# Seven-product block steps in the MLP down phases: five of eight steps instead of four, and four bank buffers instead of six

## The chip, the cores and the metric

The kernel runs on one NeuronCore of one Trainium2 chip. The metric is the device time of one launch in microseconds, the median of several runs. All matmuls work on fp32 data that is split into two fp32r parts.

## The reference, cut to what matters

A sequence of 256 tokens of width 2048 passes two transformer-like blocks. Each ends in an MLP:

```python
h = rms_norm(x, norm_mlp_g[l])
x = x + jnp.square(jax.nn.relu(h @ w_mlp_up[l])) @ w_mlp_down[l]        # first block
u = rmsnorm(x, g_mlp) @ w_up
return x + jnp.square(jax.nn.relu(u)) @ w_down                          # second block
```

w_up is 2048x8192, w_down 8192x2048. The change touches the product with w_down alone. The attention, recurrent and convolution branches before the MLPs are left as they are.

## The kernel before, in words

**Stream and slots.** All weights come from one HBM stream of 938 chunks, 128x1024 f32 (512 KB) each, in the order of use. Chunk c lives in slot c mod 4 of three buffers: `raw` (as loaded), `whi` (ScalarE's rounded copy, L648) and `wlo` (VectorE's remainder, raw minus whi, L1182). SyncE issues the load of chunk c only when `wlo` of chunk c-4 is done (L529). ScalarE and VectorE prepare chunk c+4 at the point of their programs where TensorE uses chunk c (`prep`, LEAD = 4); ScalarE may overwrite a slot of `whi` once TensorE has finished the chunk in it (`mm_done`).

**MLP.** Per layer the hidden width is cut into 4 groups (`FF_GROUPS`). A group has 32 chunks of "up" (16 hidden tiles, two chunks each, L2012 and L2015), then 32 chunks of "down". The down part has two halves (phases q = 0 and 1) of 16 chunks, each for 1024 output columns. A phase is 8 steps of a pair of chunks (256 hidden rows).

**Ordinary step** (`chunk_tok`, L2051 to L2053): 2 chunks x 2 token halves x 2 hidden tiles x 3 matmuls = 24 matmuls of 512 columns.

**Block step** (`block_step`, L2070 to L2072): a Strassen-Winograd scheme on 2x2 blocks: 7 products x 3 = 21 matmuls. It needs sums of the four weight blocks of its pair, which VectorE makes in `weight_sums` (L1201 a 128x1024 operation, L1203 and L1205 of 128x512, each waiting for the one before), ScalarE rounds (`sums_hi`, L652, 128x1536), and VectorE completes (`sums_lo`, L1187, 128x1536). `weight_sums` stands ahead of the first `wlo` of the pair and waits until both chunks of the pair have landed, and until its own `sums_lo` of the step before is through, as `sums` is a single buffer. Two products use the weights' first chunk, two the second, and the last three (from `pG` on) wait for `sums_lo`. It also needs sums of the hidden tiles (`mixed_tiles`), made in the up part.

**Which steps.** `BLOCK_STEPS` names the hidden pairs done as block steps (0 to 3 of 8), `BLOCK_ORDER` the order of the eight: 4, 0, 1, 5, 2, 6, 3, 7. So block steps stand at places 1, 2, 4 and 6. There are 13 phases with block steps: both halves of layer 0's groups 0 to 2 and of layer 1's groups 0 to 2, and the first half of layer 1's group 3.

**End of a phase.** At its last two chunks (t = 14 and 15) the four banks of shared products are copied by ScalarE (group 0, `drain_parts`) or added by VectorE (other groups, `part_sums`, L1532), and the four banks that hold columns are copied by ScalarE into `drain` buffers (L851), used round robin over `NDRAIN`; GpSimd adds each to X by a DMA (L591). A drain buffer is reused once that DMA has landed.

Of the kernel before, what the change touches and what calls it, by code (L numbers as in the profile page):

```python
# [24 lines left out]
F32 = mybir.dt.float32  # L25
F32R = mybir.dt.float32r
I32 = mybir.dt.int32
ALU = mybir.AluOpType
ACT = mybir.ActivationFunctionType
# [3 lines left out]
P = 128  # L33
# [42 lines left out]
COLS = 512  # L76
# [25 lines left out]

BLOCK_GROUPS = [(0, 0), (0, 1), (0, 2), (1, 0), (1, 1), (1, 2), (1, 3)]
SECOND_GROUPS = BLOCK_GROUPS[:-1]
N_BLOCK = 4
LATE_OUT = 2
NDRAIN = 6
DRAINS = 8 * 3
BLOCK_ORDER = ((4, 0, 1, 5, 2, 6, 3, 7), (4, 0, 1, 5, 2, 6, 3, 7))
BLOCK_STEPS = ((0, 1, 2, 3), (0, 1, 2, 3))  # L110
BLOCK_PHASES = []
BLOCK_CHUNKS = {}
BLOCK_COUNT = 0
# [186 lines left out]
def program(nc, x, x_rows, stream, gates, gateb, finalb, params, consts, onehot, table, bias_scratch, out):  # L300
    with ExitStack() as ctx:
# [5 lines left out]
        def sb(name, words, dt=F32, at=None):  # L307
            off = place[0] if at is None else at
            t = nc.alloc_sbuf_tensor_at(name, [P, words], dt, offset=off)
            if at is None:  # L310
                place[0] = off + (4 * words + 31) // 32 * 32
                assert place[0] <= top, (name, place[0], top)
            return t[:, :], off
# [14 lines left out]
        br_f, at_br = sb("branches", 12288, F32R)  # L328
# [33 lines left out]
        wk_f, at_wk = sb("wk", 9 * T)  # L362
        wk = wk_f.rearrange("p (k t) -> p k t", t=T)
        tsm = sb("tsm", 48)[0]
        drain = [sb(f"drain{k}", COLS)[0] for k in range(3)]
        ssq = tsm[:, 0:16].rearrange("p (s h n) -> p s h n", s=2, h=2)
        ss = tsm[:, 16:20].rearrange("p (s h) -> p s h", s=2)
        tv, ty, tw = tsm[:, 20:22], tsm[:, 22:24], tsm[:, 24:26]
# [74 lines left out]
        f = take("f", 16).rearrange("p (k h) -> p k h", h=2)  # L443
# [7 lines left out]
        crow = take("crow", T)  # L451
        rg = take("rg", 8)[:, 0:4].rearrange("p (g h) -> p g h", h=2)

        drain += [sb(f"drain{k}", COLS, F32, at=at_br + 4 * COLS * (k - 3))[0] for k in range(3, NDRAIN)]
        sums_hi = sb("sums_hi", 6 * COLS, F32R, at=at_br + 12 * COLS)[0].rearrange("p (k c) -> p k c", k=2)
        sums_lo = sb("sums_lo", 6 * COLS, F32R, at=at_br + 36 * COLS)[0].rearrange("p (k c) -> p k c", k=2)
        mixed_hi = sb("mixed_hi", N_BLOCK * COLS, F32R, at=at_br + 60 * COLS)[0].rearrange("p (k c) -> p k c", c=COLS)
        mixed_lo = sb("mixed_lo", 4 * COLS, F32R, at=at_br + (60 + 4 * N_BLOCK) * COLS)[0].rearrange("p (k c) -> p k c", c=COLS)
        mixed_lo = [mixed_lo[:, k, :] for k in range(4)]
        take = under(at_gth, 6 * T)  # L460
        even, mixed = take("even", T), take("mixed", COLS)
        take = under(at_wk, 9 * T)
# [170 lines left out]
        def _(act):  # L633
# [230 lines left out]
            def mlp(b, a, i0, layer, stage, gain, before):  # L864
                for g in range(FF_GROUPS):
                    p = block_group(layer, g)

                    def up(m):
                        n = m.plus(64 * layer + 16 * g)
                        c, e = m.times(2).plus(b + 64 * g), m.plus(a + 16 * g)  # L870
                        first = g == 0 and m.base == 0 and not m.terms
                        if first:
                            square_x(before, NG - 1, 8 + 24 * layer)
                            norm_hi(stage, NG - 1, gain)
                        prep(c)
                        act.wait_ge(s.mm_done, c.value(2))
                        if n.least() > 0:
                            act.wait_ge(s.up_dve, n.times(2).value())
                        apart(act)
                        A(t1, acc[e.mod(2)][:, T:2 * T], ACT.Copy).then_inc(s.up_copied, 1)  # L880
                        prep(c.plus(1))
                        act.wait_ge(s.up_dve, n.times(2).value(2))
                        apart(act)
                        part = block_tile(p, m)
                        A(tile(b_hi, m), even if part == 0 else t2, ACT.Copy).then_inc(s.hid_hi, 1)
                        if part == 1:
                            act.wait_ge(s.mixed_made, N_BLOCK * p + m.base // 2 + 1)
                            A(mixed_hi[:, m.base // 2, :], mixed, ACT.Copy).then_inc(s.mixed_hi, 1)

                    def down_pair(q):  # L890
                        c, i = b + 64 * g + 32 + 16 * q, i0 + 4 * g + 2 * q

                        def column(e, h):
                            drain_bank(tbanks(At(i + e), True)[h], rsq[:, h:h + 1], s.t_evac)

                        for t in range(16):
                            if t == 14 and not g:
                                drain_parts(layer, g, q)
                            if t == 14 and not q:
                                act.wait_ge(s.rb_ready, 4 if layer else 2)  # L900
                                act.wait_ge(s.t_evac, 2 * i)
                            if t >= 14:
                                act.wait_ge(s.t_half, i + t - 13)
                                column(t - 14, 0)
                                act.wait_ge(s.mm_done, c + t + 1)
                                column(t - 14, 1)
                            prep(At(c + t))

                    def down(n, last):
                        c, i = At(b + 64 * g + 32 + 8 * n), i0 + 4 * g + n  # L910
                        for j in range(8):
                            if last and layer == 0 and n and j in (0, 1):
                                square_x(i - 1, n - 1, 16, j, s.x2_done if j else None)
                            prep(c.plus(j))
                            if last and layer == 0 and n and j == 2:
                                norm_hi(2, n - 1, "g_mix2")
                        if last and layer == 1 and n >= LATE_OUT:
                            if n == LATE_OUT and p is not None:
                                act.wait_ge(s.m_added, 16)
                            for r in range(n if n > LATE_OUT else 0, n + 1):  # L920
                                for h in range(2):
                                    act.wait_ge(s.t_evac, 2 * (i - n + r) + h + 1)
                                    act.dma_start(out[:, h, COLS * r:COLS * r + COLS], X[:, h, COLS * r:COLS * r + COLS])\
                                        .then_inc(s.out_landed, 16)

                    fixed = 2 if p is None else 2 * N_BLOCK
                    for m in range(fixed):
                        up(At(m))
                    with act.Fori(fixed // 2, 8 if p is None else 7) as j:
                        up(At(0, (j, 2)))  # L930
                        up(At(1, (j, 2)))
                    if p is not None:
                        up(At(14))
                        up(At(15))
                    if (layer, g) in SECOND_GROUPS:
                        down_pair(0)
                        down_pair(1)
                    else:
                        for n in range(NG):
                            down(n, g == FF_GROUPS - 1)  # L940
# [226 lines left out]
        def _(dve):  # L1167
# [340 lines left out]
            def mixed_tiles(j, k, tiles):  # L1508

                a11, a21, a12, a22 = even[:, 0:P], even[:, P:T], t2[:, 0:P], t2[:, P:T]  # L1510
                s1, s2, s3, s4 = (mixed[:, P * e:P * e + P] for e in range(4))
                dve.wait_ge(s.up_dve, 2 * tiles)
                if k:
                    dve.wait_ge(s.mixed_ready, k)
                TT(s1, a21, a22, ADD).then_inc(s.mixed_step, 1)
                TT(s3, a11, a21, SUB).then_inc(s.mixed_step, 1)
                dve.wait_ge(s.mixed_step, 3 * k + 2)
                TT(s2, s1, a11, SUB).then_inc(s.mixed_step, 1)
                dve.wait_ge(s.mixed_step, 3 * k + 3)
                TT(s4, a12, s2, SUB).then_inc(s.mixed_made, 1)  # L1520
                dve.wait_ge(s.mixed_hi, k + 1)
                TT(mixed_lo[j], mixed, mixed_hi[:, j, :].bitcast(F32), SUB).then_inc(s.mixed_ready, 1)

            def part_sums(layer, g, q, banks):

# [31 lines left out]
            def mlp(b, a, i0, layer, stage, gain):  # L1557
                for g in range(FF_GROUPS):
# [61 lines left out]
                    fixed = 2 if p is None else 2 * N_BLOCK  # L1620
                    ends = g == FF_GROUPS - 1
                    if ends:
                        fixed = 8
                    done = 2 * (i0 + 4 * g)
                    for m in range(fixed):
                        up(At(m))
# [372 lines left out]
        def _(pe):  # L1999
# [58 lines left out]
            def block_step(c, j, i, g, layer, q):  # L2058
# [1 line left out]
                slot, k, p, r = c % NSLOT, BLOCK_CHUNKS[c][0], block_group(layer, g), phase(layer, g, q)  # L2060
                first, end_parts = j == BLOCK_STEPS[q][0], j == BLOCK_STEPS[q][-1]
                d1, d2, d4 = ([w[:, k % 2, COLS * e:COLS * e + COLS] for w in (sums_hi, sums_lo)] for e in range(3))
                s1, s2, s3, s4 = ([w[:, P * e:P * e + P] for w in (mixed_hi[:, j, :], mixed_lo[j])] for e in range(4))
                a = lambda r, h: [b_w[:, 2 * j + r, T * w + P * h:T * w + P * h + P] for w in range(2)]
                w = lambda e, r: [x[:, slot + e, COLS * r:COLS * r + COLS] for x in (whi, wlo)]
                c11, c21 = tbanks(At(i), True)
# [539 lines left out]
```

## Time and profile before

| | before |
|---|---|
| median of 3 runs | 2645.36 us (2644.7 to 2646.39) |
| profiled execution | 2646.3 us, its span 2644.6 us |
| TensorE (PE) busy | 2637.4 us, 13466 matmuls |
| weight loads (PEld) busy | 2231.5 us |
| VectorE (DVE) busy | 1969.4 us |
| ScalarE (ACT) busy | 1406.1 us |
| GpSimd (POOL) busy | 71.9 us |
| granted TensorE clock | 1.000 |
| HBM | 198 GB/s mean |

Matmuls are pipelined, so one's duration (389 ns) is longer than the distance to the next. The distance between the starts of weight loads is what TensorE's time is made of.

### The profile page before, as it was taken

The numbers are of one execution on the slowest core, as the hardware profiler recorded it, in microseconds if no ns is written. First come the engines' busy times: TensorE is split into PE (matmuls) and PEld (weight loads), VectorE is DVE, ScalarE is ACT, GpSimd is POOL, SyncE is SP. The second block draws the span as 40 slices with busy tenths as digits, with TensorE's granted clock in tenths as the row PEclk, the third lists the DMA queues.
The fourth block names the chain that finished last, engine by engine and source line by source line (L and its number), as shares of the span: only waits on it lengthen the run. The fifth ranks groups of instructions, "written<-read, shape, count | busy, mean of one in ns | idle before, by whom it ended". The sixth has DMA issues, their size and how long they took to land.

```text
span 2644.6 us, 39687 instructions
## 1 busy us (share of the span) xinstructions
PE 2637.4 (100%) x13466; PEld 2231.5 (84%) x13466; DVE 1969.4 (74%) x2790; ACT 1406.1 (53%) x1935; POOL 71.9 (3%) x112
## 2 busy tenths in 40 slices
PE   9999999999999999999999999999999999999999
PEld 7888888888888888888888888888788888888887
DVE  6687876555555787797797577878787878879886
ACT  6455555444444556555555455456555655555553
POOL 0100000000000001000000000000000000100000
PEclk9999999999999999999999999999999999999999
DMA  7655556666665558567576555545555675856665
GB/s 277 235 174 184 187 175 194 203 202 195 202 193 186 183 191 238 191 206 224 182 232 224 189 177 174 173 151 194 171 174 191 213 214 193 240 189 209 209 198 182
DMA packets 148634, 523.64 MB, mean 198 GB/s; under 512 B 16903, under 2 KB 17208, under 8 KB 148377
## 3 DMA queue, kind: packets, MB, share of 16 engines
q1 hardware_dynamic: 136312, 493.86, 56.5%
q0 software_dynamic: 10752, 25.45, 4.3%
q10 hardware_dynamic: 1440, 2.62, 0.3%
q8 instruction: 79, 1.29, 0.2%
q14 instruction: 51, 0.41, 0.1%
HBM read 505.08 MB, written 4.21 MB: 193 GB/s over the span
## 4 chain that ended last, share of the span: by engine, by line
PE 60%; DVE 2%; DMA 1%; ACT 1%; issue 0%; SPq 0%; ACTq 0%; DVEq 0%
PE acc L2015 16%; PE acc L2012 8%; PE acc L2033 5%; PE acc L2030 2%; PE pO L2051 2%; PE pS L2051 1%; PE pO L2053 1%; PE pG L2053 1%; PE pO L2052 1%; PE pG L2051 1%; PE pG L2052 1%; PE pS L2053 1%; PE pT L2053 1%; PE pS L2052 1%; PE pT L2051 1%; PE pT L2052 1%
## 5 line engine op out<-in xcount | busy, mean ns | idle before, releaser
L1182 DVE TENSOR_TENSOR wlo<-raw,whi 128x1024 fp32r<-128x1024 f32 x938 | 1140.5, 1223 | 439.1 <-ACT whi L648 432.1
L648 ACT ACTIVATE whi<-raw 128x1024 fp32r<-128x1024 f32 x938 | 986.3, 1056 | 723.0 <-PE pT L2053 163.4
L2015 PE MATMUL acc<-a_w,whi 128*128 128x512 f32 x2944 | 935.8, 397 | 0.1
L2012 PEld LDWEIGHTS acc<-a_w,wlo 128*128 128x128 f32 x2944 | 553.1, 188 | 129.5
L2012 PE MATMUL acc<-a_w,wlo 128*128 128x256 f32 x2944 | 578.6, 278 | 0.0
L2015 PEld LDWEIGHTS acc<-a_w,whi 128*128 128x128 f32 x2944 | 451.5, 189 | 2.5 <-DVE a_w L1236 0.8
L2033 PE MATMUL acc<-a_w,whi 128*128 128x512 f32 x592 | 198.4, 404 | 0.0
L880 ACT ACTIVATE t<-acc 128x256 f32<-128x256 f32 x128 | 48.9, 382 | 169.5 <-PE acc L2015 169.4
L2030 PEld LDWEIGHTS acc<-a_w,wlo 128*128 128x128 f32 x592 | 111.4, 188 | 24.5
L2030 PE MATMUL acc<-a_w,wlo 128*128 128x256 f32 x592 | 116.8, 279 | 0.0
L1573 DVE TENSOR_TENSOR t<-acc,t 128x256 f32<-128x256 f32 x128 | 54.0, 422 | 74.4 <-ACT t L880 74.3
L2051 PE MATMUL acc<-whi,a_w 128*128 128x512 f32 x256 | 100.2, 391 | 0.0
L2053 PE MATMUL acc<-whi,a_w 128*128 128x512 f32 x256 | 99.6, 389 | 0.0
L2052 PE MATMUL acc<-wlo,a_w 128*128 128x512 f32 x256 | 99.6, 389 | 0.0
L1187 DVE TENSOR_TENSOR sums_lo<-raw,sums_hi 128x1536 fp32r<-128x1536 f32 x52 | 91.4, 1757 | 9.0 <-ACT sums_hi L652 9.0
L2033 PEld LDWEIGHTS acc<-a_w,whi 128*128 128x128 f32 x592 | 93.9, 189 | 2.3 <-issue 2.0
L2051 PE MATMUL pS<-whi,b_w 128*128 128x512 f32 x216 | 85.2, 395 | 0.0
L2053 PE MATMUL pS<-whi,b_w 128*128 128x512 f32 x216 | 84.1, 390 | 0.0
L2052 PE MATMUL pS<-wlo,b_w 128*128 128x512 f32 x216 | 84.1, 389 | 0.0
L2051 PE MATMUL pT<-whi,b_w 128*128 128x512 f32 x216 | 84.1, 389 | 0.0
L2053 PE MATMUL pT<-whi,b_w 128*128 128x512 f32 x216 | 84.1, 389 | 0.0
L2052 PE MATMUL pT<-wlo,b_w 128*128 128x512 f32 x216 | 84.0, 389 | 0.0
(496 smaller groups left out, 4039.3 us busy)
## 6 DMA issues: line engine op xcount, KB each, us to landing
raw<-stream SPq DMA_DIRECT2D x938, 512.0 KB, 3.6
X<-drain POOLq DMA_DIRECT2D x48, 256.0 KB, 6.0
gbias<-gateb POOLq DMA_DIRECT2D x12, 256.0 KB, 4.2
X<-x_rows POOLq DMA_DIRECT2D x4, 512.0 KB, 7.5
bias_scratch<-brow POOLq DMA_DIRECT2D x8, 256.0 KB, 5.6
q<-bias_scratch POOLq DMA_DIRECT2D x8, 256.0 KB, 3.9
out<-X ACTq DMA_DIRECT2D x8, 256.0 KB, 5.1
xF<-x SPq DMA_DIRECT2D x6, 256.0 KB, 6.6
```

The lines of the kernel that those rows point to most:

```text
L648: A(whi[:, slot, :], raw[:, slot, :], ACT.Copy).then_inc(s.hi_done, 1)
L880: A(t1, acc[e.mod(2)][:, T:2 * T], ACT.Copy).then_inc(s.up_copied, 1)
L1182: TT(wlo[:, slot, :], raw[:, slot, :], whi[:, slot, :].bitcast(F32), SUB).then_inc(s.lo_done, 1)
L1187: TT(sums_lo[:, k % 2, :], sums, sums_hi[:, k % 2, :].bitcast(F32), SUB).then_inc(s.sums_lo, 1)
L1573: TT(t1, acc[e.mod(2)][:, 0:T], t1, ADD).then_inc(s.evacuated, 1)
L2012: low = lambda: MM(ps[:, T * (k % 2):T * (k % 2) + T], wl, wide[:, k0 + k, 0:T], start=False, stop=False, skip_group_check=True)
L2015: last = MM(ps, wh, wide[:, k0 + k, :], start=start and k == 0, stop=not start and k == KC - 1, skip_group_check=True)
L2030: low = lambda: MM(ps[:, T * (k % 2):T * (k % 2) + T], wl, a_w[:, m, 0:T], start=False, stop=False, skip_group_check=True)
L2033: last = MM(ps, wh, a_w[:, m, :], start=half == 0 and k == 0, stop=half == 1 and k == KC - 1, skip_group_check=True)
L2051: MM(ps, hi, wh, start=first and k == 0, stop=False)
L2052: MM(ps, hi, wl, start=False, stop=False)
L2053: end = MM(ps, lo, wh, start=False, stop=last and k == 1)
```

## The change

Five of the eight steps of each of the 13 phases are block steps. The order becomes 5, 0, 1, 2, 6, 3, 4, 7, so the block steps stand at places 1, 2, 3, 5 and 6. The stream is laid out by the same tables. To make room for a fifth pair of `mixed` tiles, two of the six drain buffers go; the fifth tiles get storage of their own. VectorE's unrolled part of the up loop grows from 8 to 10 tiles where a group has block steps.

```diff
-N_BLOCK = 4
+N_BLOCK = 5
 LATE_OUT = 2
-NDRAIN = 6
+NDRAIN = 4
 DRAINS = 8 * 3
-BLOCK_ORDER = ((4, 0, 1, 5, 2, 6, 3, 7), (4, 0, 1, 5, 2, 6, 3, 7))
-BLOCK_STEPS = ((0, 1, 2, 3), (0, 1, 2, 3))
+BLOCK_ORDER = ((5, 0, 1, 2, 6, 3, 4, 7), (5, 0, 1, 2, 6, 3, 4, 7))
+BLOCK_STEPS = ((0, 1, 2, 3, 4), (0, 1, 2, 3, 4))
...
-        drain = [sb(f"drain{k}", COLS)[0] for k in range(3)]
+        drain = [sb("drain0", COLS)[0]]
+        mixed_hi4, mixed_lo4 = sb("mixed_hi4", COLS, F32R)[0], sb("mixed_lo4", COLS, F32R)[0]
...
-        drain += [sb(f"drain{k}", COLS, F32, at=at_br + 4 * COLS * (k - 3))[0] for k in range(3, NDRAIN)]
+        drain += [sb(f"drain{k}", COLS, F32, at=at_br + 4 * COLS * (k - 1))[0] for k in range(1, NDRAIN)]
...
-        mixed_hi = sb("mixed_hi", N_BLOCK * COLS, F32R, at=at_br + 60 * COLS)[0].rearrange("p (k c) -> p k c", c=COLS)
-        mixed_lo = sb("mixed_lo", 4 * COLS, F32R, at=at_br + (60 + 4 * N_BLOCK) * COLS)[0].rearrange("p (k c) -> p k c", c=COLS)
-        mixed_lo = [mixed_lo[:, k, :] for k in range(4)]
+        mixed_hi, mixed_lo = ([sb(f"mixed_{n}{k}", COLS, F32R, at=at_br + (at + 4 * k) * COLS)[0] for k in range(4)]
+                              for n, at in (("hi", 60), ("lo", 76)))
+        mixed_hi.append(mixed_hi4)
+        mixed_lo.append(mixed_lo4)
...
                     if ends:
-                        fixed = 8
+                        fixed = max(8, fixed)
```

The other edits write `mixed_hi[j]` where `mixed_hi[:, j, :]` stood.

## Rows read from the trace of the kernel before

**Rows 1.** The page: section 1 (busy us, share, instructions), section 4 (chain).

```profile
PE 2637.4 (100%) x13466; PEld 2231.5 (84%) x13466; DVE 1969.4 (74%) x2790; ACT 1406.1 (53%) x1935; POOL 71.9 (3%) x112
...
PE 60%; DVE 2%; DMA 1%; ACT 1%; issue 0%; SPq 0%; ACTq 0%; DVEq 0%
```

**Rows 2.** Waits of the weight loads: us in total, times, longest us.

```profile
PEld pG L2070 <- DVE sums_lo L1187: 2.0, 5, 0.5
```

**Rows 3.** Busy by window: two down phases, then the next up part.

```profile
963.00:1044.00 81.00, 80.89 (x358) 66.64 (x357) 71.46 (x66) 50.21 (x55) 3.49 (x4) 1.00 0.69 212
1044.00:1127.00 83.00, 83.00 (x476) 72.31 (x475) 58.97 (x92) 44.44 (x66) 3.45 (x4) 1.00 0.66 209
```

**Rows 4.** Timeline, PEld, layer 0 group 0, first phase: places 2 to 4.

```profile
973.81 0.19 PEld L2070 LDWEIGHTS pO<-whi,b_w 128*128 128x128 f32 x1
...
976.53 0.19 PEld L2070 LDWEIGHTS pG<-sums_hi,b_w 128*128 128x128 f32 x1
...
978.57 0.19 PEld L2051 LDWEIGHTS pO<-whi,b_w 128*128 128x128 f32 x1
...
984.01 0.19 PEld L2070 LDWEIGHTS pO<-whi,b_w 128*128 128x128 f32 x1
```

**Rows 5.** Timeline, DVE, the same phase.

```profile
969.16 1.22 DVE L1201 TENSOR_TENSOR raw<-raw 128x1024 f32<-128x1024 f32 x1
...
971.74 2.52 DVE L1182 TENSOR_TENSOR wlo<-raw,whi 128x1024 fp32r<-128x1024 f32 x2
974.42 1.76 DVE L1187 TENSOR_TENSOR sums_lo<-raw,sums_hi 128x1536 fp32r<-128x1536 f32 x1 [0.15 <-ACT sums_hi L652]
976.09 2.35 DVE L1182 TENSOR_TENSOR wlo<-raw,whi 128x1024 fp32r<-128x1024 f32 x2
978.67 1.23 DVE L1201 TENSOR_TENSOR raw<-raw 128x1024 f32<-128x1024 f32 x1 [0.23 <-issue]
...
981.27 2.52 DVE L1182 TENSOR_TENSOR wlo<-raw,whi 128x1024 fp32r<-128x1024 f32 x2
...
988.62 1.23 DVE L1201 TENSOR_TENSOR raw<-raw 128x1024 f32<-128x1024 f32 x1 [0.57 <-issue]
```

**Rows 6.** The chain in order of time: start, us, what.

```profile
974.43 4.01 DMA raw<-stream
...
1014.09 5.49 DMA raw<-stream
```

**Rows 7.** Timeline, DVE then PEld, layer 0 group 0, second phase.

```profile
1002.87 1.23 DVE L1201 TENSOR_TENSOR raw<-raw 128x1024 f32<-128x1024 f32 x1 [2.55 <-DMA raw<-stream]
...
1008.21 1.76 DVE L1187 TENSOR_TENSOR sums_lo<-raw,sums_hi 128x1536 fp32r<-128x1536 f32 x1 [0.22 <-ACT sums_hi L652]
...
1015.43 1.76 DVE L1187 TENSOR_TENSOR sums_lo<-raw,sums_hi 128x1536 fp32r<-128x1536 f32 x1 [0.22 <-ACT sums_hi L652]
...
1017.33 0.19 PEld L2070 LDWEIGHTS pG<-sums_hi,b_w 128*128 128x128 f32 x1
...
1028.06 0.19 PEld L2070 LDWEIGHTS pG<-sums_hi,b_w 128*128 128x128 f32 x1 [0.53 <-DVE sums_lo L1187]
```

**Rows 8.** Timeline, DVE then PEld, layer 0 group 1, second phase.

```profile
1171.75 1.28 DVE L1532 TENSOR_TENSOR part<-acc,part 128x512 f32<-128x512 f32 x2
1173.80 1.23 DVE L1201 TENSOR_TENSOR raw<-raw 128x1024 f32<-128x1024 f32 x1 [0.77 <-issue]
...
1179.87 1.75 DVE L1187 TENSOR_TENSOR sums_lo<-raw,sums_hi 128x1536 fp32r<-128x1536 f32 x1
...
1188.90 0.19 PEld L2070 LDWEIGHTS pG<-sums_hi,b_w 128*128 128x128 f32 x1 [0.37 <-DVE sums_lo L1187]
```

**Rows 9.** The page, section 5: instructions of one line, busy us, mean ns.

```profile
L1187 DVE TENSOR_TENSOR sums_lo<-raw,sums_hi 128x1536 fp32r<-128x1536 f32 x52 | 91.4, 1757 | 9.0 <-ACT sums_hi L652 9.0
```

**Rows 10.** The page, section 6: DMA issues, KB each, us to landing.

```profile
X<-drain POOLq DMA_DIRECT2D x48, 256.0 KB, 6.0
```

**Rows 11.** Timeline, PEld: the longest idle time after the start-up.

```profile
1785.77 0.31 PEld L2112 LDWEIGHTS pT<-cst,L 128*128 128x128 f32 x3 [1.08 <-DVE L L1312]
```

More of the change, by code:

```diff
@@ L887, in up @@
                             act.wait_ge(s.mixed_made, N_BLOCK * p + m.base // 2 + 1)
-                            A(mixed_hi[:, m.base // 2, :], mixed, ACT.Copy).then_inc(s.mixed_hi, 1)
+                            A(mixed_hi[m.base // 2], mixed, ACT.Copy).then_inc(s.mixed_hi, 1)
                     def down_pair(q):
@@ L1521, in mixed_tiles @@
                 dve.wait_ge(s.mixed_hi, k + 1)
-                TT(mixed_lo[j], mixed, mixed_hi[:, j, :].bitcast(F32), SUB).then_inc(s.mixed_ready, 1)
+                TT(mixed_lo[j], mixed, mixed_hi[j].bitcast(F32), SUB).then_inc(s.mixed_ready, 1)
             def part_sums(layer, g, q, banks):
@@ L2062, in block_step @@
                 d1, d2, d4 = ([w[:, k % 2, COLS * e:COLS * e + COLS] for w in (sums_hi, sums_lo)] for e in range(3))
-                s1, s2, s3, s4 = ([w[:, P * e:P * e + P] for w in (mixed_hi[:, j, :], mixed_lo[j])] for e in range(4))
+                s1, s2, s3, s4 = ([w[:, P * e:P * e + P] for w in (mixed_hi[j], mixed_lo[j])] for e in range(4))
                 a = lambda r, h: [b_w[:, 2 * j + r, T * w + P * h:T * w + P * h + P] for w in range(2)]
```

## The prediction

> **What bounds the kernel now.** I read the page first. PE is busy 2637.4 of 2644.6 us over 13466 matmuls, and the chain of waits is PE's almost throughout [rows 1]: only 7 us of the span are not covered by matmuls. The waits of the weight loads come next, since PE's own hidden slack shows there. The one entry for a block step is five waits for `sums_lo`, 2.0 us together [rows 2]. So today PE is the bound, but five times it is VectorE that arrives a little late, always in a down phase. That is the stretch to look at, by windows: in the 81 us of two down phases DVE is busy 71.46 us; in the up part that follows, 58.97 of 83 us [rows 3]. VectorE has 24 us to spare in the up part and 9.5 us in the down phases.
>
> The page Perfetto Trace Analysis of the Trainium skill, section Identifying the Most-Contended Engine, says that matmul busy time misleads, and that weight-load busy time is to be set against the occupancy of the other engines. In the down window that is 66.64 us (82%) against DVE's 71.46 us (88%) [rows 3]. By that reading VectorE is the most contended engine there; by matmul busy time PE is, and the change would be pure gain.
>
> **What the change removes.** 13 phases get one more block step, 65 instead of the 52 of [rows 9]. A block step takes PE 978.57 - 973.81 = 4.76 us, an ordinary one 984.01 - 978.57 = 5.44 us [rows 4], that is 0.227 us for each of 21 or 24 matmuls. Saved: 13 x 0.68 = 8.8 us.
>
> **What it adds on VectorE.** A block pair prepared back to back runs from L1201 at 969.16 to the end of `sums_lo` at 974.42 + 1.76 = 976.18, 7.02 us; its second `wlo` ends at 971.74 + 2.52 = 974.26, 5.10 us after L1201. An ordinary pair takes 2.35 us [rows 5]. When two block pairs follow each other, the second's L1201 waits for the first's `sums_lo`; the two ends lie 1017.19 - 1009.97 = 7.22 us apart [rows 7]. Five block pairs and three ordinary ones ask 5 x 7.2 + 3 x 2.35 = 43 us of VectorE, while PE would need 5 x 4.76 + 3 x 5.44 = 40.1 us. Before it was 38.2 against 40.8. VectorE becomes the slower of the two in each phase, and every 7.22 us that meets 4.76 us of PE costs 2.46 us of lead.
>
> How much lead is there? A block step needs `sums_lo` 2.72 us after its start (976.53 - 973.81) [rows 4]. At place 2 it was ready at 976.18 [rows 5]: 0.35 us early. Place 1 and 2 are unchanged, so now place by place, for a first phase:
>
> - Place 3 is now a block step. It is 2.46 - 0.35 = 2.1 us late. PE first waits for its first `wlo` (L1201 and the two small sums come ahead of it), then for `sums_lo`; together 2.1 us.
> - Place 4, ordinary: VectorE needs 2.35 us, PE 5.44 us. One would expect 3.1 us to be won back, but the next block pair's L1201 needs both its chunks landed, and the second one's load can start only when the second `wlo` of the pair two places earlier is done, as it has that slot. From that `wlo` to L1201: 978.67 - 974.26 = 4.41 us, and 988.62 - 983.79 = 4.83 us [rows 5], the DMA itself being 4.01 us of it [rows 6]. I take 4.6 us. So `sums_lo` of place 5 comes 5.10 + 4.6 + 0.02 = 9.7 us after that of place 3, PE wants it after 4.76 + 5.44 = 10.2 us: 0.5 us are won back, which is what remains of lead.
> - Place 6, block: 2.46 - 0.5 = 2.0 us late.
>
> A first phase loses 4.1 us; there are 7 of them: 28.7 us.
>
> A second phase starts with VectorE later than before. Count from T, the end of `sums_lo` at place 6. PE ends that step at T + 2.1, the last ordinary step at T + 7.5, the next phase's place 0 at T + 13.0, place 1 at T + 17.7, and wants `sums_lo` of place 2 at T + 20.5. VectorE does the last pair's `wlo` by T + 2.3; the pair of place 1 can start 4.6 us later, at T + 6.9. From L1201 to the end of `sums_lo` this pair took 1009.97 - 1002.87 = 7.1 us in group 0 [rows 7], and 1181.62 - 1173.80 = 7.8 us in group 1, where VectorE also adds the product banks, half of it before L1201, half behind it [rows 8]. Place 2 follows 7.2 us later: T + 21.2 or T + 21.9, so 0.7 or 1.4 us late. Place 3 then costs the full 2.46 (no lead left) and place 6 again 2.0: 5.2 us for the 2 phases in a group 0, 5.9 us for the 4 others, 34.0 us together. This replaces the waits that these places have now, 2.0 us [rows 2], with examples of 0.53 and 0.37 us in [rows 7, 8].
>
> **Costed at nothing.** The fifth mixed tile: five operations of VectorE and one of ScalarE per group, seven times, in the up part, which has 24 us free [rows 3]; five operations can't exceed twice the three of L1201 to L1205 (2.58 us in [rows 5]), so 5 us; without the cover 7 x 5 = 35 us. The four drain buffers: each phase fills four, and the next phase comes 40 us later, against 6.0 us to landing [rows 10]; if it weren't covered, ScalarE would wait up to 6 us in 12 phases. The DMA traffic and its order are the same. The unrolled tiles change no work. At the end of a phase pair VectorE enters the up part without its lead, but there it is the faster engine by 24 us in 83.
>
> **The sum.** -8.8 + 28.7 + 34.0 - 2.0 = +51.9 us. On the profiled execution (2646.3 us, 1.7 us over its span) that is 2698; on the median of 2645.36, 2697.3 us. Unknown sizes: the time from `wlo` to L1201. With 4.2 us instead of 4.6, and the second phases' place 2 only 0.3 us late, it is 13 x 0.4 + 6 x 0.9 = 11 us less. With 5.0 us (the DMA takes 5.49 us while drains are in flight [rows 6]), 13 x 0.4 + 6 x 1.1 = 12 us more. The likeliest case so runs from 2686 to 2709.
>
> **Rivals.**
> 1. *VectorE hides it.* What speaks for it: over the window it has 9.5 us idle, and the added work, 2 x (2.58 + 1.76) = 8.7 us by [rows 5], would just fit. The time would be 2645.4 - 8.8 = 2636.6 us: faster. Against it: the idle time is in pieces that loads impose, and the lead at place 2 is 0.35 us. It decides at a lead of 2.46 us at place 3.
> 2. *Only place 3 stalls.* If VectorE ran ahead freely over an ordinary step (3.1 us won back), places 6 and 2 would be in time: 13 x 2.3 - 8.8 - 2.0 = +19 us, 2664 us. For it: the slots might be freed earlier than I count. Against: [rows 5] show 4.41 and 4.83 us of waiting at just this place.
> 3. *The clock falls.* The granted clock is 1.00 in every window I read, with an idle time of 1.08 us at the longest [rows 3, 11]; here PE would idle about 2 us, twice in a phase. If the clock fell to 1.2 GHz for one ordinary step behind each of these 26 idle times, that is 26 x 5.44 = 141 us on top, 2838 us. No row shows a fall after such an idle time. The Trainium skill's page TensorE: Matmul & The Clock Gate, section A second HAM failure mode: psum-queue depth-cycling, tells of a kernel whose short idle times between groups of matmuls let the clock swing; this trace has five short waits in its block steps and stays at 1.00.
> 4. *The steps stay four.* The tables drive all engines alike, so a change without effect would mean 2645 us. I see no way to that.
>
> **How the numbers follow.** The main case 0.84, rival 1 0.03, rival 2 0.08, rival 3 0.04, rival 4 0.01. About 0.2% (5 us) can be told from no change here. Faster 0.03, within 0.2% 0.01, slower 0.96. For 8 in 10 I take the main case's bounds, widened downward towards rival 2: 2680 to 2710. The prediction is 2697 us.
>
> **What would show it.** Right: 65 `sums_lo`; PE busy near or below 2640 us in a longer span; waits of L2070's weight loads for `wlo` and `sums_lo` at places 3 and 6 of each phase and at place 2 of second phases, about 2 us each, 60 us in all; DVE idle in down windows only ahead of L1201. Wrong: the waits of place 6 missing (rival 2), or a granted clock under 1.00 (rival 3). If `sums_lo` of place 2 in a first phase comes later than 0.35 us ahead, the edit also disturbs the up part, which I excluded.

## The result

The changed kernel takes 2700.4 us (median of 6 runs, 2698.8 to 2702.7) against 2646.0 us for the kernel before on the same chip: a ratio of 1.0205 with a 95% interval from 1.0194 to 1.0216. It is 2% slower; 2697 us was forecast. The profiled execution has a span of 2698.5 us, 53.9 us over the one before.

The page of the changed kernel, section 1 (busy us, share of the span, instructions) and the lines of section 5 for `sums_lo` and L1203 (which was L1201 before; all lines behind it move by two):

```profile
PE 2646.3 (98%) x13427; PEld 2218.9 (82%) x13427; DVE 2037.9 (76%) x2877; ACT 1426.3 (53%) x1955; POOL 72.1 (3%) x112
...
L1189 DVE TENSOR_TENSOR sums_lo<-raw,sums_hi 128x1536 fp32r<-128x1536 f32 x65 | 114.2, 1757 | 11.9 <-ACT sums_hi L654 11.8
...
L1203 DVE TENSOR_TENSOR raw<-raw 128x1024 f32<-128x1024 f32 x65 | 79.5, 1224 | 17.5 <-issue 8.2
```

39 matmuls are gone (13466 to 13427), which is 13 x 3, and `sums_lo` runs 65 times where it ran 52 times [rows 9]. The change does what it says. VectorE has 68.5 us more work, but its share hardly moves (74% to 76%): over the whole kernel it looks idle a quarter of the time. PE lost its cover: busy 2646.3 of 2698.5 us, where 7 us were uncovered before [rows 1].

The waits of the weight loads of the changed kernel (us in total, times, longest) tell who is late:

```profile
PEld pO L2072 <- issue: 51.5, 32, 2.1
PEld pG L2072 <- DVE sums_lo L1189: 20.0, 33, 0.8
```

They stand where one line with 2.0 us stood [rows 2]. `pO` is the first product of a block step, which waits for the pair's first `wlo`; `pG` is the first that needs `sums_lo`. The rows of the loads name no engine for the first kind ("issue"); the rows of the matmuls behind them name VectorE's `wlo`:

```profile
PE pO L2072 <- DVE wlo L1184: 38.9, 32, 1.7
```

By window, two down phases of layer 0 group 0, then its next up part (columns as in [rows 3]):

```profile
963.00:1052.50 89.50, 83.41 (x357) 65.78 (x356) 79.60 (x73) 53.89 (x59) 4.56 (x6) 1.00 0.63 196
1052.50:1135.50 83.00, 83.00 (x478) 72.44 (x477) 61.47 (x98) 45.02 (x66) 2.45 (x3) 1.00 0.65 204
```

The down phases take 89.5 instead of some 81 us, the up part its 83 us as before, with 2.5 us more work on VectorE (1.8 us of it are the five operations of the fifth mixed tile, by their means in the trace). The whole loss lies in the down phases, and the granted clock stays at 1.00.

The first phase close by. Timeline of VectorE, places 2 to 6 of layer 0 group 0 in the changed kernel:

```profile
968.49 1.22 DVE L1203 TENSOR_TENSOR raw<-raw 128x1024 f32<-128x1024 f32 x1
...
973.75 1.76 DVE L1189 TENSOR_TENSOR sums_lo<-raw,sums_hi 128x1536 fp32r<-128x1536 f32 x1
975.64 1.23 DVE L1203 TENSOR_TENSOR raw<-raw 128x1024 f32<-128x1024 f32 x1
...
978.24 2.51 DVE L1184 TENSOR_TENSOR wlo<-raw,whi 128x1024 fp32r<-128x1024 f32 x2
980.97 1.76 DVE L1189 TENSOR_TENSOR sums_lo<-raw,sums_hi 128x1536 fp32r<-128x1536 f32 x1 [0.22 <-ACT sums_hi L654]
982.64 2.35 DVE L1184 TENSOR_TENSOR wlo<-raw,whi 128x1024 fp32r<-128x1024 f32 x2
984.92 1.23 DVE L1203 TENSOR_TENSOR raw<-raw 128x1024 f32<-128x1024 f32 x1
...
990.26 1.76 DVE L1189 TENSOR_TENSOR sums_lo<-raw,sums_hi 128x1536 fp32r<-128x1536 f32 x1 [0.22 <-ACT sums_hi L654]
992.16 1.23 DVE L1203 TENSOR_TENSOR raw<-raw 128x1024 f32<-128x1024 f32 x1
```

and, of TensorE's weight loads in the same phase, the first of place 2, then those that waited:

```profile
973.23 0.19 PEld L2072 LDWEIGHTS pO<-whi,b_w 128*128 128x128 f32 x1
...
979.57 0.19 PEld L2072 LDWEIGHTS pO<-whi,b_w 128*128 128x128 f32 x1 [1.62 <-issue]
982.78 0.19 PEld L2072 LDWEIGHTS pG<-sums_hi,b_w 128*128 128x128 f32 x1 [0.61 <-DVE sums_lo L1189]
996.09 0.19 PEld L2072 LDWEIGHTS pO<-whi,b_w 128*128 128x128 f32 x1 [1.15 <-issue]
999.30 0.19 PEld L2072 LDWEIGHTS pG<-sums_hi,b_w 128*128 128x128 f32 x1 [0.60 <-DVE sums_lo L1189]
```

The reader is to see that VectorE has no gap over 0.22 us from 968 to 992 us, and that `sums_lo` ends at 975.51 and 982.73, 7.22 us apart, and 0.05 us ahead of the `pG` load that waited for it. These are places 3 (979.57) and 6 (996.09), and no others.

### The profile page after: what moved, and what is told of

It reads as the page before. It is cut to its first block and busy times, and to the rows that moved or that the text cites. A ratio compares the mean times of both kernels' runs of the same rounds, so it can differ in the third digit from the quotient of the medians.

```text
span 2698.5 us, 39599 instructions
## 1 busy us (share of the span) xinstructions
PE 2646.3 (98%) x13427; PEld 2218.9 (82%) x13427; DVE 2037.9 (76%) x2877; ACT 1426.3 (53%) x1955; POOL 72.1 (3%) x112
## 5 line engine op out<-in xcount | busy, mean ns | idle before, releaser
L1189 DVE TENSOR_TENSOR sums_lo<-raw,sums_hi 128x1536 fp32r<-128x1536 f32 x65 | 114.2, 1757 | 11.9 <-ACT sums_hi L654 11.8
L1575 DVE TENSOR_TENSOR t<-acc,t 128x256 f32<-128x256 f32 x128 | 54.0, 422 | 66.7 <-ACT t L882 66.6
L654 ACT ACTIVATE sums_hi<-raw 128x1536 fp32r<-128x1536 f32 x65 | 95.7, 1473 | 0.0
L1203 DVE TENSOR_TENSOR raw<-raw 128x1024 f32<-128x1024 f32 x65 | 79.5, 1224 | 17.5 <-issue 8.2
L593 POOL DMA_DIRECT2D X<-drain x48 | 41.6, 913 | 1304.4 <-ACT drain L853 1304.1
L2053 PE MATMUL pS<-whi,b_w 128*128 128x512 f32 x190 | 75.1, 395 | 0.0
L2055 PE MATMUL pS<-whi,b_w 128*128 128x512 f32 x190 | 74.0, 390 | 0.0
L2054 PE MATMUL pS<-wlo,b_w 128*128 128x512 f32 x190 | 74.0, 390 | 0.0
```

The costliest lines, as they stand in the source:

```text
L654: A(sums_hi[:, k % 2, :], sums, ACT.Copy).then_inc(s.sums_hi, 1)
L1189: TT(sums_lo[:, k % 2, :], sums, sums_hi[:, k % 2, :].bitcast(F32), SUB).then_inc(s.sums_lo, 1)
L1203: TT(both(0, at + CW), both(at + CW, COLS), both(at, CW), SUB).then_inc(s.sums_step, 1)
L2053: MM(ps, hi, wh, start=first and k == 0, stop=False)
L2054: MM(ps, hi, wl, start=False, stop=False)
L2055: end = MM(ps, lo, wh, start=False, stop=last and k == 1)
```

## The experiments

Theory A in the texts below is the prediction's: VectorE needs 7.2 us for a block pair that TensorE consumes in 4.76 us, and the lead it has is small and restored slowly.

**The rest of the edit, without the steps.**

```diff
-BLOCK_ORDER = ((5, 0, 1, 2, 6, 3, 4, 7), (5, 0, 1, 2, 6, 3, 4, 7))
-BLOCK_STEPS = ((0, 1, 2, 3, 4), (0, 1, 2, 3, 4))
+BLOCK_ORDER = ((4, 0, 1, 5, 2, 6, 3, 7), (4, 0, 1, 5, 2, 6, 3, 7))
+BLOCK_STEPS = ((0, 1, 2, 3), (0, 1, 2, 3))
```

> The changed kernel with the old steps and order: four block steps per phase, but four drain buffers, and the fifth mixed tile made in each group and used by no step. Theory A (VectorE's 7.2 us per block pair against TensorE's 4.76 us makes the loss): no change from the kernel before, 2646 us, within 2 us, as both edits lie under cover. Theory B (the buffers or the fifth mixed tile cost something): slower, by a part of the 54 us.

Measured: 2647.7 us, ratio 1.0006 (0.9997 to 1.0015). No change that can be told: buffers and fifth tile together cost 4 us at the most (0.15%), so at least 50 of the 54 us are those of the block steps and their order.

**One half at a time.** The edit gives five steps and the new order to one half only, the other keeps the old table entry.

> Five block steps in first halves only (7 phases), four in second halves in the old order. Theory A: 7 x (2.1 at place 3 + 2.0 at place 6 - 0.68) = +24 us, and the second halves still start with a late VectorE, so their place 2 keeps its 1.1 (group 0) or 1.8 us (others), less the 0.3 us it has today: +7 us. Together +31 us, 2677 us. Rival (each half pays only for itself, nothing carries over): +24 us, 2670 us.

Measured: 2677.6 us, ratio 1.0118 (1.0103 to 1.0134), 31.5 us over the kernel before.

> Five block steps in second halves only (6 phases). Theory A: place 3 costs 2.5 us, place 6 2.0 us, place 2 stays near today's 0.2 us as the first half no longer ends late: 6 x (4.5 - 0.68) = +23 us, 2669 us. First and second halves alone then add up to the whole change. Rival (the second half is late by itself): place 2 late by 1.6 us here too, +32 us.

Measured: 2668.4 us, ratio 1.0085 (1.0069 to 1.0100), 22.3 us over. The two add up to 53.8 us, against 54.4 for the whole change. The first half costs more than its own stalls (24 us), so the late start it hands to the second half is real: in its trace the waits at place 2 of second phases average 1.75 us, where the kernel before has 0.2.

**The same steps at other places.** The two orders are

```diff
-(5, 0, 1, 2, 6, 3, 4, 7)
+(5, 0, 1, 6, 2, 3, 4, 7)    # first kernel
+(5, 0, 1, 2, 3, 4, 6, 7)    # second kernel
```

> The changed kernel with the ordinary step in the middle moved from place 4 to place 3 (order 5, 0, 1, 6, 2, 3, 4, 7), so block steps at places 1, 2, 4, 5, 6. Theory A: the budget of VectorE decides, not the pattern: the lead is 0.35 at place 2, 0.8 at place 4, so 1.6 us late at place 5 and 2.5 at place 6, together the same 4.1 us per first phase; +54 us, 2699 us, within 3. Rival (only a third block step in a row stalls, rival 2 of the prediction): place 4 and 5 stall not at all, one stall per phase, near 2664 us.

Measured: 2700.3 us, ratio 1.0205 (1.0189 to 1.0221): the very time of the changed kernel. In first phases the loads now wait 1.65 us on average at place 5 and 2.6 us at place 6, none at place 4. The stalls moved with the pattern, their sum did not.

> The changed kernel with the five block steps in one row (order 5, 0, 1, 2, 3, 4, 6, 7). Theory A (a lead that each block step shortens by 2.46 us and that ordinary steps restore only up to about 3 us): places 3, 4 and 5 are late by 2.3, 2.4 and 2.4 us in either half, places 3 to 5 of second halves alike; per group 13 us over the kernel before, +85 us, 2731 us. Rival (only the number of block steps counts, however they stand): 2700 us as with the two other orders.

Measured: 2732.0 us, ratio 1.0324 (1.0307 to 1.0341). The waits of its first phase, timeline of the weight loads:

```profile
979.60 0.19 PEld L2072 LDWEIGHTS pO<-whi,b_w 128*128 128x128 f32 x1 [1.63 <-issue]
982.81 0.19 PEld L2072 LDWEIGHTS pG<-sums_hi,b_w 128*128 128x128 f32 x1 [0.60 <-DVE sums_lo L1189]
986.82 0.19 PEld L2072 LDWEIGHTS pO<-whi,b_w 128*128 128x128 f32 x1 [2.09 <-issue]
990.03 0.19 PEld L2072 LDWEIGHTS pG<-sums_hi,b_w 128*128 128x128 f32 x1 [0.62 <-DVE sums_lo L1189]
994.04 0.19 PEld L2072 LDWEIGHTS pO<-whi,b_w 128*128 128x128 f32 x1 [2.09 <-issue]
997.26 0.19 PEld L2072 LDWEIGHTS pG<-sums_hi,b_w 128*128 128x128 f32 x1 [0.59 <-DVE sums_lo L1189]
```

Steps that follow each other without any lead come every 7.22 us (979.60, 986.82, 994.04): TensorE runs at VectorE's pace. Afterwards three ordinary steps in a row give VectorE more time than it can turn into lead, as by the program it may be only four chunks ahead. Same work, 32 us slower by order alone.

**VectorE's work taken away, and added.**

```diff
-TT(sums_lo[:, k % 2, :], sums, ...)
+n = 3 * COLS if k in (0, 1, 30, 31) else COLS
+TT(sums_lo[:, k % 2, 0:n], sums[:, 0:n], ...)
```

> The changed kernel with VectorE's sums_lo cut from 1536 to 512 columns (the other columns are written once per layer and then left stale, so the output is not the reference's); TensorE's matmuls are the same. That takes some 1.07 us from each of 65 block pairs, 70 us of VectorE's time. Theory A: the deficit per block pair falls from 2.46 to 1.4 us; place 3 of first halves in time, 0.5 us late at place 6, 1.2 and 0.9 us at places 3 and 6 of second halves: +8 us, 2654 us. Rival (the loads' latency makes the stalls, VectorE only waits for them): 2690 us or more.

Measured: 2658.5 us, ratio 1.0047 (1.0031 to 1.0064): 42 us of the 54 are gone with one operation shortened by a microsecond in 61 of the 65 block pairs. It stayed 4 us above what was expected; 3.3 us of that are waits at place 3 in the first phase of each layer, where the two pairs ahead are still made at full width, which the expectation had overlooked. The rival (2690 us or more) is out.

```diff
+TT(sums_lo[:, k % 2, :], sums, ...).then_inc(s.sums_twice, 1)
+dve.wait_ge(s.sums_twice, k + 1)
 TT(sums_lo[:, k % 2, :], sums, ...).then_inc(s.sums_lo, 1)
```

> The kernel before (four block steps) with sums_lo made twice on VectorE, which adds about 1.85 us to each of the 52 block pairs and nothing anywhere else. Theory A: the spare time in the down phases is gone: place 2 about 3.5 us late in first halves, 4 us in second ones, places 4 and 6 about 1 us each; 11 us per group, +70 us, 2716 us. Rival (VectorE has 9.5 us idle in 81 us of down phases, 8 x 1.85 = 15 us only overfills it by 5 us per group): +35 us, 2680 us.

Measured: 2720.2 us, ratio 1.0280 (1.0263 to 1.0297). The kernel before, with its 24 + 21 matmul pattern untouched, loses 74 us from VectorE's work alone: at place 2 loads wait 3.4 us in first and 4.4 us in second phases. (Its mean granted clock was 0.997; the last section shows that this cost it nothing between places 2 and 6.)

**Loads that land earlier.**

```diff
-sp.dma_start(raw[:, slot, :], stream[ds(c, 1)]...)
+n = CW if isinstance(c, int) and c < NSLOT else COLS
+sp.dma_start(raw[:, slot, 0:n], stream[ds(c, 1), :, 0:n]...)
```

> The changed kernel with loads of half the bytes (each DMA brings 512 of a chunk's 1024 columns; the other half stays stale, so the output is not the reference's). Loads land earlier; no engine's work changes. Theory A: place 3's stalls stay at 2.1 to 2.5 us, as they are VectorE's own time, place 6 falls from 2.0 to about 1.5 us and place 2 of second halves from 1.6 to 0.6 us: +42 us, 2688 us. Rival (with no load to wait for, VectorE wins back all 3.1 us over an ordinary step, rival 2 of the prediction): place 6 in time, about +20 us, 2666 us.

Measured: 2686.8 us, ratio 1.0153 (1.0136 to 1.0170). Timeline of VectorE between places 3 and 5 of the first phase:

```profile
981.00 1.76 DVE L1190 TENSOR_TENSOR sums_lo<-raw,sums_hi 128x1536 fp32r<-128x1536 f32 x1 [0.23 <-ACT sums_hi L655]
982.67 2.35 DVE L1185 TENSOR_TENSOR wlo<-raw,whi 128x1024 fp32r<-128x1024 f32 x2
984.95 1.22 DVE L1204 TENSOR_TENSOR raw<-raw 128x1024 f32<-128x1024 f32 x1
...
990.27 1.76 DVE L1190 TENSOR_TENSOR sums_lo<-raw,sums_hi 128x1536 fp32r<-128x1536 f32 x1 [0.22 <-ACT sums_hi L655]
```

With no wait ahead of L1204 the two `sums_lo` still end 9.27 us apart, against 10.2 us of TensorE, and they do so in all phases but one (9.37 us). Even instant loads would win back only 0.9 us, and place 6 stays 1.7 us late. In the changed kernel the same distance is 9.29 to 10.4 us, and the phase shown above has the 9.29: there no load held VectorE up ahead of place 5. Place 2 of second phases falls from 1.6 to 0.3 us. So loads of half the size win back 13.6 of the 54 us, and most of the rest is VectorE's own time.

**The waits inside a pair.** ScalarE's second `whi` waits for the first sum only, not for all three, first in the changed kernel, then in the kernel before:

```diff
 if second:
-    act.wait_ge(s.sums_made, k + 1)
+    act.wait_ge(s.sums_step, 2 * k + 1)
 A(whi[:, slot, :], raw[:, slot, :], ACT.Copy).then_inc(s.hi_done, 1)
 if second:
+    act.wait_ge(s.sums_made, k + 1)
```

> The same edit in the changed kernel (five block steps). Theory A: 7.2 falls to 6.8 us, the loss per block pair from 2.46 to 2.04 us; place 3 of first halves 1.4 us late (2.1 before the edit), place 6 1.4 us (2.0), second halves 1.1, 2.0 and 1.4 us at places 2, 3 and 6: +33 us over the kernel before, 2680 us. VectorE's busy time stays the same. Rival (VectorE's busy time alone counts, not its waits inside a pair): 2700 us.

Measured: 2682.4 us, ratio 1.0139 (1.0124 to 1.0155). `sums_lo` now ends 6.75 us after the one before it. Timeline of VectorE, places 2 and 3:

```profile
973.85 1.75 DVE L1190 TENSOR_TENSOR sums_lo<-raw,sums_hi 128x1536 fp32r<-128x1536 f32 x1
975.73 1.23 DVE L1204 TENSOR_TENSOR raw<-raw 128x1024 f32<-128x1024 f32 x1
...
978.33 2.35 DVE L1185 TENSOR_TENSOR wlo<-raw,whi 128x1024 fp32r<-128x1024 f32 x2
980.60 1.75 DVE L1190 TENSOR_TENSOR sums_lo<-raw,sums_hi 128x1536 fp32r<-128x1536 f32 x1
```

The two `wlo` take 2.35 instead of 2.51 us and the 0.22 us ahead of `sums_lo` are gone. 18 us came back with VectorE's work the same: what counts is the pair's whole duration, its waits for ScalarE included.

> The kernel before, where ScalarE's whi of a block pair's second chunk waits only for the first weight-sum operation (L1201) and no longer for all three; the sums' rounding still waits for all three. Takes a wait of VectorE of some 0.4 us out of each block pair. Theory A: nothing but the 1.8 us of stalls that the kernel before has can be won: 2644.3 us, 2 us less than before. Rival (the pair's 7.2 us has no share in the time while TensorE is the bound): 2646 us.

Measured: 2644.7 us, ratio 0.9995 (0.9986 to 1.0004). The interval holds no change. The 2.0 us of waits for `sums_lo` [rows 2] are gone from its trace; one wait of 0.2 us is left in its block steps. It is the fastest of the kernels tried, by an amount that these runs can't tell from nothing.

**First `wlo` ahead of the sums.** The cut shows VectorE's part; the waits of ScalarE and TensorE are changed to match.

```diff
-if k is not None and not second:
-    weight_sums(c.base, slot, k)
-dve.wait_ge(s.hi_done, c.value(1))
-TT(wlo[:, slot, :], ...).then_inc(s.lo_done, 1)
+dve.wait_ge(s.hi_done, c.value(1))
+TT(wlo[:, slot, :], ...).then_inc(s.lo_first if first else s.lo_done, 1)
+if first:
+    weight_sums(c.base, slot, k)      # its last operation now raises lo_done
```

> The changed kernel with the first wlo of a block pair ahead of the weight sums instead of behind them. TensorE gets the first weights 2.6 us earlier, VectorE's work is the same; but the first wlo no longer fills the time in which VectorE waits for ScalarE's second whi, so a pair takes 8.4 instead of 7.2 us back to back. Theory A (what ends a step is sums_lo, and the pair's whole duration sets its time): 3.6 us lost per block pair, 2.7 at place 2, 3.4 at places 3 and 6: +118 us, 2764 us. Rival (TensorE's first wait, 1.6 us for the first wlo, is the larger part of the stall and goes away): faster than the changed kernel, near 2665 us.

Measured: 2774.8 us, ratio 1.0486 (1.0470 to 1.0502), 129 us over the kernel before. The larger wait, for the first `wlo`, was no lever: the wait moved to the second `wlo`. The waits of the loads, then the timeline of VectorE, place 3:

```profile
PEld pS L2074 <- DVE wlo L1184: 97.0, 39, 3.2
...
978.31 1.22 DVE L1184 TENSOR_TENSOR wlo<-raw,whi 128x1024 fp32r<-128x1024 f32 x1
979.45 1.22 DVE L1205 TENSOR_TENSOR raw<-raw 128x1024 f32<-128x1024 f32 x1
...
983.32 1.23 DVE L1184 TENSOR_TENSOR wlo<-raw,whi 128x1024 fp32r<-128x1024 f32 x1 [1.20 <-ACT whi L651]
984.76 1.76 DVE L1191 TENSOR_TENSOR sums_lo<-raw,sums_hi 128x1536 fp32r<-128x1536 f32 x1 [0.22 <-ACT sums_hi L655]
```

The 1.20 us ahead of the second `wlo` is the hole that the first one used to fill.

**Block steps spread out, with four of them** (second halves in the order 4, 0, 5, 1, 6, 2, 3, 7).

> The kernel before with block steps at places 1, 3, 5, 6 in second halves (order 4, 0, 5, 1, 6, 2, 3, 7), first halves unchanged. Theory A: place 2's stalls of second halves go (1.3 us together, and 0.5 at place 4), place 6 has 0.05 us of lead: 2644.5 us, at most 2 us less than before, at the limit of what can be told. Rival (spreading frees more than the stalls, as TensorE's load waits are undercounted): 2640 us or less.

Measured: 2650.3 us, ratio 1.0019 (1.0010 to 1.0028): 4.3 us slower, where 1.5 us faster was expected. Theory A as I had sized it missed here. The stalls of places 2 and 4 in second phases are gone, but place 6 waits 1.1 us on average. Timeline of VectorE at place 3:

```profile
1005.10 2.52 DVE L1182 TENSOR_TENSOR wlo<-raw,whi 128x1024 fp32r<-128x1024 f32 x2
...
1013.77 1.23 DVE L1201 TENSOR_TENSOR raw<-raw 128x1024 f32<-128x1024 f32 x1 [1.60 <-DMA raw<-stream]
```

From the second `wlo` (1007.62) to L1201 it is 6.15 us, not the 4.6 us I had taken from first phases; in the six second phases it is 5.5 to 6.7 us. The drains of the last phase go out at that time. By queue, from 1006 to 1014 us (packets, MB, share of the 16 DMA engines; q0 is the queue of the drains, q1 that of the loads):

```profile
q0 software_dynamic: 459, 0.82, 59.1%
q1 hardware_dynamic: 371, 1.38, 46.8%
```

That the drains are what slows the load is the likeliest reading; no run takes them away. In that stretch an ordinary step and the block step behind it do not win back lead but lose 1.1 us: the two `sums_lo` end 11.27 us apart, against 10.2 us of TensorE.

## Why the prediction was right, and where it was off

The time lies 3 us from the forecast, and the side, the place and the mechanism are those of the main case. Read load by load, TensorE lost 66.6 us in the block steps of the changed kernel and 1.8 us in those of the kernel before. In first phases it lost 28.8 us (28.7 forecast), in second phases 37.8 us (34.0). With the 8.8 us saved that makes 56.0 us, against 53.9 us by the spans; the 2 us between are not explained, and that they offset part of what the second phases were under-sized by is luck. By its steps:

- **What is saved.** 39 matmuls; that each is worth 0.227 us was read from the rows and isn't measured apart. The sum above closes with it to 2 us.
- **Place 3 of first phases**, 2.1 us late. In the rows of the result, place 3 would have started at 973.23 + 4.76 = 977.99 and started at 979.57; `pG` came 0.49 us later than it would after that: 2.07 us. Right. (The waits of the loads sum to 2.15 us without the usual 0.04 us each, as a load runs a little ahead of its matmul; the 71.5 us of the waits are thus some 5 us more than TensorE lost.)
- **Lead won back by place 5**, 0.5 us forecast; in first phases `sums_lo` was ready 0.6 us ahead of `pG` on average (0.16 to 0.91). From the second `wlo` to L1203 it was 4.2 to 4.9 us where 4.6 us was taken. In two of the seven first phases, that of the rows of the result among them, VectorE had no wait there at all: its own work filled the time, so the load was not the limit that the step made it in each phase.
- **Place 6**, 2.0 us: 2.0 us for TensorE in first phases, 2.2 us in second ones.
- **Place 3 of second phases**, 2.46 us: 2.6 us of load waits, 2.5 us for TensorE.
- **Place 2 of second phases**, 0.7 us in a group 0 and 1.4 us in others: the term that was mis-sized. It measured 1.1 and 1.85 us of load waits (1.0 and 1.8 us for TensorE), about 2 us more in all six. About half of that is the time from the second `wlo` to L1203 of place 1, put at 4.6 us here too and measured at 4.6 to 5.1 us (4.8 on average). The rest is in small pieces: TensorE wanted `sums_lo` at T + 20.4, not 20.5, and its load follows it by 0.05 us. The 6.15 us of the spread order belong to a load later in the phase.
- **Costed at nothing**: drain buffers and fifth tile; together they cost 4 us at the most.
- **Rival 2 was mispriced.** I let an ordinary step win back 3.1 us if the loads did not hold VectorE up. But the block pair behind it takes VectorE 2.3 us more than TensorE again, so that at most 0.9 us remain; the kernel with half loads showed 0.9 us, and 2687 us where that rival said 2664. It is out as a mechanism, and its time could never have been reached that way.
- **Rival 1** fell as forecast: VectorE was idle 9.9 us in the window of 89.5 us, as before in that of 81 us (9.5 us), but had no gap over 0.22 us while the third pair was made. Rival 3 did not occur in the changed kernel (the last section has where it did).
- **Signs and readings.** PE busy was named as a sign at or below 2640 us and is 2646.3 us; why it rose with 39 matmuls fewer isn't shown. The waits of the loads sum to 71.5 us, where 60 were named. And [rows 1] give PE 60% of the chain, which is not "almost throughout"; that PE was the bound before rests on its 2637.4 busy of 2644.6 us.

In the window of the result the weight loads fill 65.78 of 89.5 us (73%) and VectorE 79.60 (89%), and it is VectorE that sets the pace. The page Perfetto Trace Analysis of the Trainium skill, section Identifying the Most-Contended Engine, judges VectorE by its busy share and TensorE by that of its weight loads, and so names VectorE. It named VectorE in the kernel before too (82% against 88% [rows 3]), where TensorE still set the pace: its matmuls covered 80.89 of the 81 us, and a shorter chain on VectorE won nothing that can be told (2644.7 us). So the two shares pointed at the engine that would bind next, and did not tell how near it was; the lead of 0.35 us did.

## What to carry to other kernels

When work moves from a full engine to one that looks a quarter idle, compare the two engines' time per unit of work in the stretch where it lands, and the lead that the consumer's rows show there (ready time against first use): here 7.2 against 4.76 us with 0.35 us of lead. Of what was tried against the loss, a shorter producer's chain won back the most: 42 us with its last operation cut (which leaves part of the sums stale) and 18 us with only a wait on a third engine gone. Loads of half the size won back 13.6 us. Another order of the five steps won nothing or cost 32 us, and serving the consumer's first wait cost 74 us. A share over the kernel says nothing of all this.

## What the runs showed of the hardware that was not expected

In their profiled executions three variants had a mean granted clock under 1.000: 0.988 with the first `wlo` ahead, 0.997 with `sums_lo` made twice, 0.999 with the ordinary step at place 3. In the first, by window (columns as in [rows 3]):

```profile
1000.00:1004.00 4.00, 1.54 (x7) 0.95 (x7) 2.58 (x3) 3.23 (x3) 0.00 (x0) 1.00 0.40 131
1004.50:1007.50 3.00, 2.86 (x8) 1.90 (x7) 3.00 (x4) 2.42 (x3) 0.00 (x0) 0.50 0.51 165
1008.00:1012.00 4.00, 4.00 (x20) 3.25 (x19) 1.60 (x2) 3.13 (x6) 0.00 (x0) 1.00 0.85 277
```

and the weight load that ended the idle time ahead of the slow stretch:

```profile
1003.14 0.19 PEld L2074 LDWEIGHTS pS<-whi,mixed_hi 128*128 128x128 f32 x1 [2.88 <-DVE wlo L1184]
```

Behind 2.88 us without a weight load the clock was 1.2 GHz, and 8 matmuls ran in 3 us. It did not fall behind each such wait: the equal one that ends at 984.60 us has 1.00 behind it.

What the lower clock cost depended on what came next. In that kernel `pG` of place 3 follows `pG` of place 2 after 8.13 us in first phases, with no slow stretch between them, and after 8.13 us (once 7.97) in second phases, with one. With `sums_lo` made twice, `pG` of place 6 follows that of place 2 after 22.1 us in all phases but one (22.8 us), and a slow stretch lies in five of those that took 22.1 us. There it cost nothing, as TensorE would have waited for VectorE anyway. Behind place 6 of second phases it did cost: from that `pG` to the one of place 2 in the next group it is 113.2 to 113.4 us wherever that group follows at once (five times), against 109.5 us in the changed kernel and 2.6 us more of waiting at place 2. That leaves 1.0 to 1.3 us each time. For the six second phases this makes, as an estimate, 7 of the 11 us by which the kernel missed its expectation. The changed kernel's waits, 2.1 us at the longest, left it at 1.00 throughout, so rival 3 of the prediction did not happen, but in these variants of the same kernel it did.
